# The expert loop of TensorE: head at slot 0 of an instruction block, and a hint for its back edge

**Profile.** One profiled execution on the slowest core, in us unless ns is written; L12 is line 12 of the kernel. 1 busy time (PEld: TensorE's weight loads), 2 busy tenths in 40 slices (PEclk: granted clock), 3 DMA queues, 4 the chain that ended last, 5 costly groups with the idle time before them and its releaser, 6 DMA issues.

```text
span 2782.8 us, 49450 instructions
## 1 busy us (share of the span) xinstructions
PE 2574.6 (93%) x20567; PEld 1565.4 (56%) x20567; DVE 1501.6 (54%) x2280; ACT 680.1 (24%) x1674; POOL 429.5 (15%) x397
## 2 busy tenths in 40 slices
PE   7999899999989999999999999678889888988887
PEld 4554456666667777744664674345555544555553
DVE  6557644366771111234400343777777776777775
ACT  3120000244441111112110222123333332333333
POOL 0220104000010101140200011213111222111221
PEclk9999999999999999999999999889999998999999
DMA  4111111000010101121113002378666767666766
GB/s 154 31 50 47 50 46 31 1 16 1 1 46 23 46 23 46 61 106 30 31 31 121 31 1 91 121 269 277 206 243 228 252 223 240 227 239 225 246 219 242
DMA packets 190074, 317.97 MB, mean 114 GB/s; under 512 B 6122, under 2 KB 69951, under 8 KB 189216
## 3 DMA queue, kind: packets, MB, share of 16 engines
q1 hardware_dynamic: 181952, 292.87, 30.2%
q0 software_dynamic: 7904, 21.76, 3.0%
HBM read 288.40 MB, written 26.21 MB: 113 GB/s over the span
## 4 chain that ended last, share of the span: by engine, by line
PE 85%; DVE 8%; issue 4%; ACT 1%; DMA 1%; SPq 0%; POOL 0%; POOLq 0%; DVEq 0%; ACTq 0%
PE banks L1631 27%; PE banks L888 24%; PE banks L1219 9%; PE banks L1079 5%; PE banks L1391 4%; PE banks L1308 4%; PE banks L1484 3%; PE banks L1099 2%; PE banks L1155 2%; DVE arena L2419 2%; PE banks L904 1%; PE banks L1114 1%; PE banks L1614 1%; DMA arena<-in_w_exp_up 1%; DVE arena L2964 1%
## 5 line engine op out<-in xcount | busy, mean ns | idle before, releaser
L1631 PE MATMUL banks<-arena 128*32 128x256 f32 x13536 | 782.9, 391 | 98.2 <-issue 94.5
L888 PE MATMUL banks<-arena 128*128 128x128 f32 (+2 forms) x2934 | 769.8, 422 | 20.4 <-ACT arena L1820 8.0
L1631 PEld LDWEIGHTS banks<-arena 128*32 128x32 f32 x13536 | 437.6, 113 | 429.0 <-issue 150.8
L888 PEld LDWEIGHTS banks<-arena 128*128 128x128 f32 x2934 | 492.1, 191 | 313.5 <-issue 262.0
L2964 DVE TENSOR_TENSOR arena<-arena 128x1024 f32<-128x1024 f32 x370 | 454.5, 1252 | 21.8 <-PE banks L1631 10.9
L721 POOL TENSOR_TENSOR arena<-arena 128x512 f32<-128x512 f32 (+2 forms) x124 | 184.9, 1504 | 1276.7 <-DMA arena<-in_w_br_hyena 567.6
L1219 PE MATMUL banks<-arena 128*128 128x320 f32 x896 | 243.2, 433 | 0.5 <-ACT arena L1932 0.5
L1219 PEld LDWEIGHTS banks<-arena 128*128 128x128 f32 x896 | 169.8, 190 | 70.3 <-ACT arena L1932 1.0
L2990 DVE TENSOR_TENSOR arena<-banks,arena 64x256 f32<-64x256 f32 x224 | 95.3, 426 | 191.0 <-ACT arena L2089 182.5
L2089 ACT ACTIVATE arena<-banks 64x256 f32<-64x256 f32 x224 | 84.2, 376 | 414.5 <-PE banks L1631 414.4
L1079 PE MATMUL banks<-arena 128*128 128x512 f32 (+1 forms) x384 | 142.9, 522 | 2.5 <-DVE arena L2459 2.5
(11 more groups left out here) (285 smaller groups left out, 2213.0 us busy)
## 6 DMA issues: line engine op xcount, KB each, us to landing
arena<-in_w_exp_gate SPq DMA_DIRECT2D x32, 2048.0 KB, 9.0
arena<-in_w_exp_up SPq DMA_DIRECT2D x32, 2048.0 KB, 14.0
arena<-in_w_exp_down SPq DMA_DIRECT2D x32, 2048.0 KB
arena<-in_w_in SPq DMA_DIRECT2D x36, 512.0 KB, 4.4
arena<-in_x_prompt SPq DMA_DIRECT2D x8, 1024.0 KB, 8.5
residual_rows<-arena SPq DMA_DIRECT2D x10, 512.0 KB, 2.6
normed_rows<-arena SPq DMA_DIRECT2D x10, 512.0 KB, 2.6
arena<-residual_rows SPq DMA_DIRECT2D x5, 1024.0 KB, 12.3
```

The source lines that it names most:

```text
L888: last = pe.matmul(out, l, r, start=(n == 0), stop=(n == len(pairs) - 1))
L1631: last = pe.matmul(PS[CS * o:CS * (o + 1), bank, 0:256], lhs[:, k, :], r[:, k, rhs], start=(start and k == 0), stop=(k == 3), tile_positio ...
```

**Old kernel.**

- median of 3 runs: 2784.95 us (2782.67 to 2790.04)
- the profiled execution: 2784.56 us, its span 2782.8 us
- TensorE matmuls busy: 2574.6 us, 93% of the span
- VectorE, ScalarE, GpSimd busy: 1501.6, 680.1, 429.5 us
- chain that ended last: PE 85%, DVE 8%, issue 4%
- mean granted TensorE clock: 0.965 of full

**Computes.**

```python
def expert_choice_ffn(h, w_router, w_gate, w_up, w_down):
    ...
    cap = EC_CAPACITY_FACTOR * T // N_EXPERTS       # 128 prompt rows, 32 sample rows
    aff = jax.nn.softmax((xt @ w_router).astype(F32), axis=-1)
    g, idx = lax.top_k(aff.T, cap)
    xe = xt[idx]
    he = jax.nn.silu(jnp.einsum('ecd,edf->ecf', xe, w_gate)) * jnp.einsum('ecd,edf->ecf', xe, w_up)
    ye = jnp.einsum('ecf,efd->ecd', he, w_down) * g[..., None].astype(h.dtype)
    y = jnp.zeros((T, D), h.dtype).at[idx.reshape(-1)].add(ye.reshape(-1, D))
    return y.reshape(B, L, D)
```

**Change tried.**

```diff
             turn_slots(0, True)
             expert(0, True)
-            with pe.Fori(1, NE - 1) as e:
+            with nc.Fori(1, NE - 1, engines=[mybir.EngineType.PE], hint_back_edge=True, head_slot={mybir.EngineType.PE: 0}) as e:
                 expert(e, False)
             last_e = NE - 1
             gate_up(last_e, 0, False, MID)
```

**Forecast.** TensorE was taken to set the pace. Per jump 7.3 - 0.5 + 2.4 = 9.2 us, 120 us for 13, less about 5 us for branch and exit and 10 us for new waits: 105 us less, 2680 us, range 2658 to 2725.

**After the run.** New time over old: 0.9528, so faster.

The kernel with the change took 2655.39 us (median; 2653.07 to 2656.63), the kernel before 2786.7 us beside it: a ratio of 0.9528, 95% interval 0.9512 to 0.9545, 131 us less. The forecast was 2680 us with a range of 2658 to 2725 us: the direction was right, the gain a quarter larger than said.

What follows compares the result with a forecast made beforehand.

Steps and rivals of the forecast that it cites:

- TensorE sets the pace: Expert stage: TensorE bounds it; from 1500 us on nearly all its lost time is issue, 94.5 us in 26 pieces.
- the issue time at the jumps is code being fetched: At each jump back, 1.78 us of issue fetches the loop head's block and 4.38 us the block behind it.
- both pauses of a jump go: TensorE's 13 jumps back: the second piece should go, the hint take most of the first; 7.3 us a jump, ScalarE's 0.5 stays.
- the clock comes back with them: Behind each jump's stall the clock is 0.52; the matmuls there lose about 2.4 us a jump, which is regained.
- New waits on VectorE and on the transfers of weights: Each loop turn: VectorE and weight loads use the pause to catch up; about 0.8 us a turn (10 us) given back.
- 0.5 us a jump that ScalarE would keep: After a turn's last unit, ScalarE's 0.5 us before the next turn stays, subtracted from the 7.3 us a jump.
- The clock, 2.4 us a jump: Matmuls behind a jump's pauses: about 2 us for the 340 and 0.4 us for the 12, at 55 ns each.
- The branch into the loop and the exit, 5 us: TensorE's loop entry and end: the branch in and a mispredicted exit give back about 5 us.
- the second pause to the slot: Head at slot 0 puts over a hundred matmuls, about 6 us, before the next block; covers 5.4 us, so this piece goes.
- the first to the hint: At the jump back, the hint should take most of the first issue piece, 1.78 us in the chain.
- That placing and hint do not reach the fetcher, or that the early fetch throws out a needed block: Strongest way to no gain: every turn still pays both pieces plus one more branch, 2790 us; no separate chance given.
- That only the second pause goes and the clock still falls: In-between case at the jumps: 13 times 4.6 us gained, 2725 us; no separate chance given.

**Why the gain was larger, and what made it.**

**Main cause.** The hint at the top of TensorE's loop, for the branch at its bottom, is enough for the whole gain. With the hint alone the kernel took 2656.4 us, with the hint and the head at slot 0 2655.4 us, with slot 0 alone 2716.2 us, before 2786 to 2788 us. What the hint does is visible in TensorE's instruction queue: 189 packets of 16 KiB before, 72 with the hint, and 189 or 190 with the loop's head at slot 0, 128 or 208 of a block and no hint. Without the hint each of the 13 jumps back had 9 blocks fetched again, and TensorE stood still twice a jump, 94.5 us in all, until the head's block and the next one had come: in the trace of the kernel before the first pause of each jump ends 1.7 to 1.9 us after a packet of this queue has landed, and the second 1.2 to 1.5 us after the next one has. With it the body of about 1815 slots (884 matmuls, 884 weight loads and 49 others a turn, 1817, in the records of the kernel before) stays loaded from its first turn to its last: the queue moves no packet from 1930 to 2581 us.

**The sum, and where the time came from.** A turn of the loop fell from a mean of (2696.85 - 1914.45) / 13 = 60.18 us to 49.78 us, 10.4 us for each of 13 jumps, 135.3 us. Of the 10.4, 7.27 us are the pauses themselves (94.5 / 13). The other 3.1 us are matmuls that ran slower behind them, nearly all of it by the clock: the granted clock was 0.52 in the 6 us around the end of a jump's second pause, and is 1.00 now. A small part is no clock at all: behind a pause with the clock at 1.00 the next 352 matmuls took 19.20 us, without a pause 18.95 us. The profiled span fell by 131.5 us; the 3.8 us between the two are a later start, 1918.26 against 1914.45 us at the same point of the stage. 2.3 us of it are there at 810 us already, far ahead of the loop. The two kernels without a slot reached this point at 1914.5 and 1914.7 us, the six with one at 1917.2 to 1921.0 us; whether the slot has a share in it is open.

**Where the prediction failed.** It forecast 105 us less, and 131 us came. It said that TensorE sets the pace, that the issue time at the jumps is code being fetched, that both pauses of a jump go, and that the clock comes back with them. All of that is as the traces show. What failed is the sum: 10, 6.5 and 5 us were set against the gain for things that did not come, and the clock was priced 0.7 us a jump (9.5 us) too low. Together that is 31 us, and 105 + 31 = 136 us is what the turns gave (135.3 us). The terms:

- New waits on VectorE and on the transfers of weights, which were thought to use the pause to catch up, 10 us: none came. VectorE was at 5.8 of 6 us ahead of the jump before and still is, yet from 1885 to 2612 us of the kernel after no wait of TensorE is listed. A high busy share in one window was taken for a limit. VectorE works ahead of TensorE, on the next matrix's weights, so it can be full there and have slack over the turn: in the 12 us from 2112 us on in the kernel before, around a pause, it was busy for 3.0 us.
- 0.5 us a jump that ScalarE would keep, 6.5 us in all: none stayed. The chain put a ScalarE copy between the last matmul of a turn and the first of the next, but in the kernel after 544 matmuls run across the jump without a gap. The chain names the event that came last before a start. The code has the first unit of a turn wait for the last copy but one (`wait("y_act", e * DYA - 1)`), which had ended at 2111.0 us where the turn's last matmul ended at 2112.2 us; the last copy is asked for 32 matmuls later. The description of the kernel before, which has the loop head wait for the last bank, is wrong in this.
- The clock, 2.4 us a jump: 3.1 us measured. It was read off one jump, whose 340 matmuls took 20.61 us; over the 13 jumps of the trace they took 20.1 to 21.7 us, 21.0 us in the mean. The rate of 55 ns a matmul, too, made the 352 matmuls 0.4 us longer than the 18.95 us that they take now.
- The branch into the loop and the exit, 5 us: no pause at either. With the hint alone the exit cost 2.3 us once. The count of slots suggests why: from slot 0 the body ends about 25 slots into its last block, and the code behind the loop begins in the same block; with the head near slot 228 (an estimate from the matmuls ahead of the boundary) it ends at the last slots of its last block, and the code behind is in a block that no turn with the hint has fetched. That this is the 2.3 us is argued from the counts; a packet of the instruction queue does start at this exit.

The whole size could be read at once from expert 0, which has no jump in it: from 1864.68 to 1914.45 us it took 49.77 us in the kernel before, 10.4 us less than the mean turn of 60.18 us, and the turns of the kernel after take 49.78 us. This single subtraction, in the trace of before, would have given 135 us.

**Which part does what.** The prediction gave the second pause to the slot and the first to the hint. For the slot alone that is right: at slot 0 the second pause is gone, at slot 128 0.1 to 2.4 us of it remain, at slot 208 3.5 to 4.8 us, because the first matmul of the next block comes 5.4 to 6.6 us after the turn's first matmul, and the slots before the boundary hide what they last. Without a hint 2716.2, 2733.1 and 2779.7 us follow, in that order. But the hint does more than was said: it takes both pauses, and with it the place of the head made no difference to the time (2655.4 us at slot 0, 2656.4 us where it had been).

**How the hint does it.** With two experts in a turn of the loop, a body of 15 blocks, the hint no longer stopped the fetching: 170 packets, 175 without it. The kernel took 2663.5 us with it and 2678.8 without, and the pause at a jump was 1.2 us against 2.7 us. So two effects are shown: for the body of 8 blocks, no fetches and no pause; for the one of 15, the head's fetch begins earlier and somewhat less than half of the pause is left. The packets show how. Without the hint two of them start at each jump, 1.7 to 1.9 us and, at five of the six, 0.4 us ahead of the end of the turn's last matmul, and the next turn begins 1.7 us after the second has landed. With the hint there is one, 1.6 to 1.9 us ahead. The records do not name the blocks, but the counts fit: the longer kernel holds one more written-out expert in its code, 7 blocks over the 72, so 91 of its 170 packets are fetched again, 15 for each of 6 jumps and one more, and 15 blocks is the body; without the hint it is 96, or 16. One body and one block more is also what the loop of one expert shows without a hint: 8 blocks of body and 9 packets. The reading that fits both is that without a hint the fetcher goes on to the block behind the body and turns to the head only at the jump, and that with the hint it fetches the head in that block's place. That is a reading of counts and times, not shown block by block. Why one block fetched behind the body goes together with all eight of it being fetched again is open: no kernel here had a body of seven blocks or fewer without a hint.

How much TensorE can hold is told by these runs only so far: with the hint a body of 8 blocks stayed loaded over 13 jumps back (72 packets), and one of 15 blocks was fetched again at each of 6 (170).

**The rivals of the prediction.** That placing and hint do not reach the fetcher, or that the early fetch throws out a needed block, was priced at 2790 us: the 117 packets saved rule it out. That only the second pause goes and the clock still falls, 2725 us, is what slot 0 alone did, 2716.2 us.

**What to carry to other kernels.**

When an engine shows issue time just after each turn of a loop, count the packets of its instruction queue: if they rise with the turns (here 9 for each jump back, 189 against 72), the body is fetched again, and a hint for the jump back is the first thing to try, placing the head the second. Here the hint saved the whole pause with a body of 8 blocks and somewhat more than half of it with 15. Before setting costs against the gain in such a sum, look for a turn in the same trace that has no jump in it; its length shows what a turn without a pause takes, and what the other engines did in that turn shows whether they can keep the pace. A pause costs TensorE more than its length where the granted clock falls behind it, here 3.1 us on top of 7.3.

**What the runs showed of the hardware.**

- A jump back over 1815 slots cost nothing measurable with a hint; without one it cost 4.7 us at slot 0 (60.8 us over 13 jumps) and 10.4 us where the head lay 12 matmuls before a block's end.
- From the landing of the last packet ahead of a turn's first matmul to that matmul it was 1.7 to 2.0 us in the three kernels with the head at slot 0 and a pause at the jump, with the hint and without.
- One pause is enough for the clock to fall to 0.50: with slot 0 and no hint it was 0.50 from 2105 to 2108 us, behind a pause that ended at 2104.2 us. With the two pauses of the kernel before it was 0.50 from 2117 to 2123 us, in part while TensorE stood still.
- The price of a pause in clock depends on more than its length. With slot 0 and no hint each of the 13 pauses (2.7 to 3.4 us, ScalarE's 0.5 us in them) was followed by 352 matmuls in 20.6 to 20.9 us where a turn was one expert. Where a turn was two, the same matmuls took 20.89 us behind one of the six pauses (2.5 to 2.9 us) and 19.20 us, at a clock of 1.00, behind the other five. Why is open.
